# Block 2 with queries, keys and gates features-first, loaded forget sums and joined differential maps

### What does this kernel compute?

```python
# a: 6 heads of 128, b: 6 heads (128 + 64 rotary), c: 4 heads of two maps of 64, values of 128
logf = jax.nn.log_sigmoid((a_f + b_forget[l]).astype(jnp.float32))
cum_logf = jnp.cumsum(logf, axis=1)
a_out = a_out.reshape(Bsz, S, A_DIM) * jax.nn.silu(a_gate)

q = jnp.einsum('bsr,rn->bsn', _rms_norm(b_cq, mla_q_norm_g[l]), w_uq[l])
q = q.reshape(Bsz, S, B_HEADS, B_NOPE + B_ROPE)
kv = jnp.einsum('bsr,rn->bsn', _rms_norm(b_ckv, mla_kv_norm_g[l]), w_ukv[l])
b_out = b_out.reshape(Bsz, S, B_DIM) * jax.nn.silu(b_gate)

# _fox_attention (a)
s = jnp.einsum('bqhd,bkhd->bhqk', q[:, q0:q1], k[:, :q1]).astype(jnp.float32) * scale
decay = cum_t[:, :, q0:q1, None] - cum_t[:, :, None, :q1]
s = jnp.where(_frame_mask(q0, q1), s + decay, -jnp.inf)
# _diff_attention (c)
w = (p1 - lam * p2).astype(v.dtype)
return jnp.einsum('bhqk,bkhd->bqhd', w, v[:, :q1_])

c_out = _rms_norm(c_out, diff_subln_g[l]) * (1.0 - lam_init)
c_out = c_out.reshape(Bsz, S, C_DIM) * jax.nn.silu(c_gate)
mixed = jnp.concatenate([a_out, b_out, c_out], axis=-1)
x = x + jnp.einsum('bsm,md->bsd', mixed, w_out[l])
```

### What does the change do?

In each block 2 layer: queries, keys and the gates of a and b (and the non-rotary queries and the keys of b) are computed with the weight tile stationary and all 256 tokens moving, so that they come out features-first; their rows are scaled by a row of token scales on VectorE. The outputs of a and b come out features-first too, with the softmax weights divided before the transpose rather than the output after. The cumulative forget sums go through DRAM and return as rows on all partitions, in place of a matmul per head. The two maps of a differential head are joined on VectorE, and one transpose and one value product serve both. Of the 27 turns a layer, 5 stay. Loads of the latent weights are cut into up to six column ranges.

```diff
+            for kind, tt, cols, at in [("x", 0, [(W_B, 416)], BCQ), ("x", 0, [(W_B + 416, 416)], BCQ + 416)] + \
+                    [("x", 0, [(W_A + 1536, 388)], AV), ("x", 0, [(W_A + 1924, 386)], AV + 388)] + \
+                    [("x", 4, [(W_A + 512 * i, 512)], (AQ, 6, 4 * i)) for i in range(3)] + \
+                    [("x", 4, [(W_C + 512 * i, 512)], (CQ, 4, 4 * i)) for i in range(2)] + [("x", 0, [(W_C + 1024, 512)], CV)] + \
+                    [("gate", 4, [(W_AG, 512)], (AG, 6, 0)), ("gate", 4, [(W_AG + 512, 256), (W_BG, 256)], (AG, 6, 4)),
+                     ("gate", 4, [(W_BG + 256, 512)], (AG, 6, 8)), ("gate", 0, [(W_CG, 512)], CG)]:
+                x.append(Piece(l, len(x), w, cols, 16, at, kind, tt))
...
+            nope, rot = [(192 * i, P) for i in range(6)], [(192 * i + P, 64) for i in range(6)]
+            key, val = [(T * i, P) for i in range(6)], [(T * i + P, P) for i in range(6)]
+            lat = [Piece(l, None, w_uq_2[l], nope[0:4], 4, 0, "q", 4), Piece(l, None, w_uq_2[l], nope[4:] + rot[0:4], 4, 4, "q", 2, 0),
+                   Piece(l, None, w_uq_2[l], rot[4:], 4, None, "q", 0, 256)] + \
+                  [Piece(l, None, w_ukv_2[l], key[0:4], 2, KVB, "kv", 4),
+                   Piece(l, None, w_ukv_2[l], key[4:] + val[0:2], 2, KVB + 512, "kv", 2, KVB + 768),
+                   Piece(l, None, w_ukv_2[l], val[2:], 2, KVB + 1024, "kv")]
...
+            def term(part, k, start=False, stop=False):
+                bank, o, lh, ll, wh, wl, *stationary = part
+                feat, weight = ((lh, wh), (ll, wh), (lh, wl))[k]
+                return pe.matmul(o, weight, feat, start=start, stop=stop) if stationary else \
+                    pe.matmul(o, feat, weight, start=start, stop=stop)
...
+                if (pc.k, s) in ahead:
+                    ahead[pc.k, s]()
...
+                    for t in range(pc.tt):
+                        w = slice(o + t * P, o + (t + 1) * P)
+                        parts.append((t // 2, PS[:, 2 * b + t // 2, (t % 2) * T:(t % 2 + 1) * T], hh[:, kt, :], hl[:, kt, :],
+                                      WHI[:, w], WLO[:, w], True))
...
+                if pc.kind in ("x", "gate") and pc.tt:
+                    row = RROW.unsqueeze(1).broadcast_to((P, 2, T))
+                    eng.tensor_tensor(dst.rearrange("p (j x) -> p j x", j=2), src.rearrange("p (j x) -> p j x", j=2),
+                                      row, ALU.mult).then_inc(done, 1)
...
+                    piece_sp(eng, pc, {(6, 2): lambda: cum_row_out(eng, l), (7, 0): lambda: cum_row_in(eng, l)})
...
+                if job["form"] == "turned":
+                    eng.matmul(o[:, 0:T], job["v"](0), pt[:, 0:T], start=True, stop=False)
+                    mm = eng.matmul(o[:, P:T], job["v"](1), pt[:, T:3 * P], start=False, stop=True)
+                else:
+                    eng.matmul(o[:, 0:P], pt[:, 0:P], job["v"](0), start=True, stop=True)
+                    eng.matmul(o[:, P:T], pt[:, P:2 * P], job["v"](0), start=True, stop=False)
+                    mm = eng.matmul(o[:, P:T], pt[:, 2 * P:3 * P], job["v"](1), start=False, stop=True)
...
+                if job["form"] in ("turned", "second"):
+                    chain(op)
+                    for hf in range(2):
+                        op = eng.tensor_scalar(blk(PR[b], hf), blk(PR[b], hf), rinv(b, hf), None, ALU.mult)
+                if job["form"] == "second":
+                    chain(op)
+                    for hf in range(2):
+                        op = eng.scalar_tensor_tensor(blk(PR[b], hf), blk(PR[1 - b], hf), rinv(1 - b, hf), blk(PR[b], hf),
+                                                      ALU.mult, ALU.add)
...
-            def pre_pe(i, m):
-                def go(pe, b):
-
-                    ge(pe, S("fx_mask"), m)
-                    row = [LFG[:, h, i:i + 1].broadcast_to((P, P)) for h in range(2)]
-                    pe.matmul(PS[:, 7, 0:T], row[0], CST[:, C_TRI:C_TRI + T], start=True, stop=False)
-                    pe.matmul(PS[:, 7, P:T], row[1], CST[:, C_TRI:C_TRI + P], start=False, stop=True)\
-                      .then_inc(S("fx_cum"), 1)
-                return go
...
+        def cum_row_out(sp, l):
+            sp.wait_ge(S("cum_tmp"), l + 1)
+            for h in range(2):
+                sp.dma_start(cum_dram[l].ap()[:, h * P:(h + 1) * P], CTMP[6 * h:6 * h + 6, :]).then_inc(S("cum_st"), 16)
+
+        def cum_row_in(sp, l):
+            sp.wait_ge(S("cum_st"), 32 * (l + 1))
+            row = cum_dram[l].ap().rearrange("a n -> (a n)").rearrange("(o n) -> o n", o=1)
+            sp.dma_start(AD[:, 3328:4864], row.broadcast_to((P, 6 * T))).then_inc(S("cum_in"), 16)
...
+                at(18, lambda: scale_row(eng, who, l, tally))
+                at(24, lambda: eng.wait_ge(S("osc_row"), l + 1))
+            elif dve:
+                at(20, lambda: scale_row(eng, who, l, tally))
...
-            turns = att2_turns_a()
-            if pe:
-                at(54, lambda: evicted(eng, x[5]))
-                at(78, lambda: evicted(eng, x[8]))
-            for k in range(6):
-                at(54 + k + late, lambda k=k: turn(eng, who, [turns[k]], tally, 7))
...
-            merged = merged2_turns(l)
-            for k, t in enumerate((104, 105, 106, 109, 110, 111)):
-                if pe and t in (104, 109):
-                    at(t, lambda t=t: eng.wait_ge(S("ga_out" if t == 104 else "gb_out"), l + 1))
-                at(t + late, lambda k=k: turn(eng, who, [merged[k]], tally, 7))
...
-            return ([(lambda j, h, i=i: QB[:, h, (2 * i + j) * 192:(2 * i + j) * 192 + P],
-                      tiles(QB, 2 * i * 192, 192, 2), 2, None) for i in range(3)]
-                    + [(lambda j, h, i=i: b2(h, KVB + (2 * i + j) * T), tiles(B2, KVB + 2 * i * T, T, 2), 2, None)
-                       for i in range(3)]
-                    + [(lambda j, h: QR[:, h, j * P:(j + 1) * P], tiles(QR, 0, P, 2), 2, None),
...
+                     e.wait_ge(S("gated2"), 2 * l + 1 + kt // 6) if kt in (0, 6) else None)
```

More of the change, by code:

```diff
@@ L99, in build_program @@
     gate_dram = [nc.dram_tensor(f"gate_row{z}", (KT, P), F32, kind="Internal") for z in range(2)]
+    cum_dram = [nc.dram_tensor(f"cum_row{l}", (6, T), F32, kind="Internal") for l in range(2)]
     ctx = ExitStack()
@@ L238, in build_program @@
         place, g, cc = {}, 0, 0
-        two_loads = set()
+        loads = {}
         for name, slots, chunks in (("w_in", 44, 11), ("w_out", 16, 0), ("w_up", 88, 0), ("w_down", FT, 0)):
@@ L242, in build_program @@
             if name != "w_in":
-                two_loads.update(range(g, g + slots))
+                loads.update((gs, 2) for gs in range(g, g + slots))
             else:
-                two_loads.update(g + i for i, (k, _) in enumerate(HEAD) if len(first_pieces[k].cols) == 2)
+                loads.update((g + i, len(first_pieces[k].cols)) for i, (k, _) in enumerate(HEAD))
                 for k, pc in enumerate(first_pieces):
@@ L252, in build_program @@
                 pc.g0, pc.cn = g, cc
-                if len(pc.cols) == 2:
-                    two_loads.update(range(g, g + pc.spc))
+                loads.update((gs, len(pc.cols)) for gs in range(g, g + pc.spc))
                 g, cc = g + pc.spc, cc + 1
             place[f"w_out_2{l}"] = (g, cc)
-            two_loads.update(range(g, g + 16))
+            loads.update((gs, 2) for gs in range(g, g + 16))
             g += 16
@@ L260, in build_program @@
         for gs in range(g):
-            filled[gs % RAW] += 32 if gs in two_loads else 16
+            filled[gs % RAW] += 16 * loads.get(gs, 1)
             uses.append(filled[gs % RAW])
@@ L290, in three_terms @@
         def three_terms(pe, parts, hi_at, lo_at, first, last):
+            def term(part, k, start=False, stop=False):
[3 more added lines that the diff above has]
+                    pe.matmul(o, feat, weight, start=start, stop=stop)
             pe.wait_ge(S("hi_done"), hi_at)
             seen = set()
[L295 to L298, removed]
+            for part in parts:
+                term(part, 0, start=first and part[0] not in seen)
+                seen.add(part[0])
+                term(part, 1)
             pe.wait_ge(S("lo_done"), lo_at)
             left = [part[0] for part in parts]
-            for bank, o, lh, ll, wh, wl in parts:
-                left.remove(bank)
-                mm = pe.matmul(o, lh, wl, start=False, stop=last and bank not in left)
+            for part in parts:
+                left.remove(part[0])
+                mm = term(part, 2, stop=last and part[0] not in left)
             mm.then_inc(S("mm_done"), 1)
@@ L582, in build_program, with piece_sp @@
         LATH, LATL = (t[:, :].rearrange("p (k t) -> p k t", t=T) for t in (LATHI, LATLO))
-        def piece_sp(sp, pc):
+        def piece_sp(sp, pc, ahead):
             for s in range(pc.spc):
+                if (pc.k, s) in ahead:
+                    ahead[pc.k, s]()
```

(168 more changed lines are left out.)

149 lines of the change are left out of this document (72 added, 77 removed).

### Where does the old version spend its time?

The page is one execution under the profiler, slowest core; times in us unless marked ns, Lnnn a source line. Parts: engine busy times, 40 slices in busy tenths (PEclk is TensorE's granted clock), DMA queues, the critical chain, the costliest instruction groups (busy, mean ns, idle before and its releaser), DMA issues.

```text
span 2223.4 us, 31099 instructions
## 1 busy us (share of the span) xinstructions
PE 2124.9 (96%) x12048; PEld 1863.1 (84%) x12048; DVE 1457.5 (66%) x2156; ACT 1029.3 (46%) x1536; POOL 135.1 (6%) x117
## 2 busy tenths in 40 slices
PE   4889999998999999998999999999989999999997
PEld 4768788777999999997888888888778988888876
DVE  5968998886677577656676665455557655455566
ACT  1234445634444445444454454344555544445454
POOL 0100000022000000000020201000001120000100
PEclk9999999999999999999999999999999999999999
DMA  9979698684777678547556455444444545444543
GB/s 352 387 270 347 231 368 293 219 309 143 237 237 235 194 241 269 177 129 275 189 173 205 150 172 182 146 133 151 152 152 167 193 143 196 140 149 136 170 166 119
DMA packets 244377, 461.17 MB, mean 207 GB/s; under 512 B 14750, under 2 KB 154252, under 8 KB 243724
## 3 DMA queue, kind: packets, MB, share of 16 engines
q1 hardware_dynamic: 244236, 459.22, 60.9%
HBM read 457.05 MB, written 2.12 MB: 207 GB/s over the span
## 4 chain that ended last, share of the span: by engine, by line
PE 82%; DVE 8%; issue 3%; DMA 3%; ACT 2%; SPq 1%; POOL 0%; DVEq 0%; ACTq 0%; POOLq 0%
PE PS L296 18%; PE PS L303 18%; PE PS L298 17%; PE PS L1238 7%; PE PS L1239 7%; PE PS L1243 7%; PE PS L1109 2%; DVE WLO L287 2%; DMA BIG<-w_ada 2%; DVE AD L383 1%; ACT WHI L279 1%; PE PS L1052 1%; DMA AD<-w_ada 1%; PE PS L394 1%; PE PS L1117 1%
## 5 line engine op out<-in xcount | busy, mean ns | idle before, releaser
L287 DVE TENSOR_TENSOR WLO<-RAWT,WHI 128x1024 fp32r<-128x1024 f32 (+5 forms) x694 | 832.3, 1204 | 418.3 <-ACT WHI L279 417.8
L279 ACT ACTIVATE WHI<-RAWT 128x1024 fp32r<-128x1024 f32 (+5 forms) x694 | 691.8, 1015 | 344.5 <-PE PS L1243 204.8
L296 PE MATMUL PS<-WHI,HH 128*128 128x512 f32 (+4 forms) x1944 | 774.1, 398 | 29.9 <-ACT WHI L279 15.4
L298 PE MATMUL PS<-WHI,HLO 128*128 128x512 f32 (+4 forms) x1944 | 753.8, 388 | 0.0
L303 PE MATMUL PS<-WLO,HH 128*128 128x512 f32 (+4 forms) x1944 | 515.8, 387 | 4.1 <-DVE WLO L287 4.1
L296 PEld LDWEIGHTS PS<-WHI,HH 128*128 128x128 f32 x1944 | 368.8, 190 | 107.2 <-issue 19.6
L303 PEld LDWEIGHTS PS<-WLO,HH 128*128 128x128 f32 x1944 | 367.4, 189 | 74.4 <-DVE WLO L287 6.7
L298 PEld LDWEIGHTS PS<-WHI,HLO 128*128 128x128 f32 x1944 | 369.5, 190 | 62.7
L1238 PE MATMUL PS<-HH,WHI 128*128 128x256 f32 x1376 | 331.9, 282 | 8.5 <-POOL HLO L975 4.9
L1239 PE MATMUL PS<-HLO,WHI 128*128 128x256 f32 x1376 | 330.1, 281 | 0.0
L1238 PEld LDWEIGHTS PS<-HH,WHI 128*128 128x128 f32 x1376 | 261.8, 190 | 10.5 <-POOL HLO L975 6.7
(11 more groups left out here) (283 smaller groups left out, 1628.2 us busy)
## 6 DMA issues: line engine op xcount, KB each, us to landing
RAWT<-w_up SPq DMA_DIRECT2D x168, 512.0 KB, 4.8
AD<-w_ada SPq DMA_DIRECT2D x152, 512.0 KB, 6.1
RAWT<-w_in SPq DMA_DIRECT2D x72, 1024.0 KB, 5.2
RAWT<-w_out SPq DMA_DIRECT2D x96, 512.0 KB, 4.2
RAWT<-w_down SPq DMA_DIRECT2D x86, 512.0 KB, 4.7
RAWT<-w_in SPq DMA_DIRECT2D x40, 924.0 KB, 4.9
BIG<-w_ada SPq DMA_DIRECT2D x40, 512.0 KB, 10.3
RAWT<-w_in SPq DMA_DIRECT2D x16, 832.0 KB, 4.6
```

The costliest lines, as they stand in the source:

```text
L279: act.activation(WHI[:, (q % HL) * GR:(q % HL) * GR + size], r, ACT.Copy).then_inc(S("hi_done"), 1)
L287: dve.tensor_tensor(WLO[:, (q % HL) * GR:(q % HL) * GR + size], r, h.bitcast(F32), ALU.subtract)\
L296: pe.matmul(o, lh, wh, start=first and bank not in seen, stop=False)
L298: pe.matmul(o, ll, wh, start=False, stop=False)
```

### How long did it take before?

| | before |
|---|---|
| median of 3 runs | 2220.54 us |
| profiled execution | 2225.18 us, span 2223.4 us |
| TensorE busy | 2124.9 us (96%) |
| VectorE / ScalarE / GpSimd busy | 66% / 46% / 6% |
| DMA | 461.17 MB, mean 207 GB/s |
| chain that ended last | PE 82%, DVE 8%, issue 3%, DMA 3%, ACT 2% |

### Did it help?

The edit saved 1.7% of the run time.

The kernel after takes 2179.95 us, the median of 4 runs (2176.96 to 2184.32), against 2218.53 us of before beside it (2212.93 to 2221.94). The ratio is 0.9828, 95% interval 0.981 to 0.9846: 1.7% faster, 38.6 us between the medians.

What follows compares the result with a forecast made beforehand. The prediction took block 2 to be bound by TensorE: 2220.5 us less 34 us of TensorE work and 3 us of idle time, plus 4 us of waits, gives 2187 us, range 2168 to 2206.

Steps and rivals of the forecast that it cites:

- TensorE bounds block 2, so only its work counts: Block 2: TensorE never idles in full weight products, so TensorE work taken out counts while other engines stay ahead.
- The turned products cost the same: Block 2 features-first products: 256-column matmuls at 0.113 us, 0.225 us for the work of a 512-column one at 0.223 us.
- 44 turns at 0.43 us, 19 us: Block 2, TensorE: 22 of 27 turns a layer go, each four transposes taking 0.43 us; 9.5 us a layer saved.
- Joined maps, 7.3 us: Block 2, each layer: four value products of 0.66 us and four softmax-weight turns of 0.25 us go, saving 3.6 us.
- Forget sums, 8 us: Block 2, each layer: six forget-sum products of about 0.66 us each leave TensorE, saving 4.0 us.
- 3 us of idle time at the ends of the layers go with the output turns: Layer ends: some of TensorE's 3.2 us idle around the first layer's end may go; 3 us saved for both layers.
- 4 us lost to the drained weight ring and the cut loads: Sync queue: waiting for forget sums drains the four-slot ring, and latent loads become short rows; 2 us a layer allowed.

Runs made afterwards that it cites:

- maps apart: Kernel after, but each map of a differential head has its own weight turn and value product again: 2192.74 us, ratio to before 0.9873.
- turns back: Kernel after plus bare transposes of 22 turns a layer on TensorE, which nobody waits for or evicts: 2208.64 us, ratio to before 0.9932.
- sums back: Kernel after, but forget sums made by two matmuls a head again, without the DRAM trip and its two waits: 2190.38 us, ratio to before 0.9869.
- all three: Kernel after with bare transposes of 22 turns a layer, forget sums per head by matmuls and separate maps together: 2217.09 us, ratio to before 0.9983.

### Why was the prediction right, and where it was off?

The prediction was 2187 us (2168 to 2206), faster; measured were 2179.95 us. The main cause of the gain is TensorE work that stood between the weight products and is no longer done. In block 2 TensorE spends 33.7 us less on it, of a stretch that is 36.7 us shorter. Giving all of it back, with the features-first products kept, brought the kernel to 2217.1 us, 0.17% below before.

- *TensorE bounds block 2, so only its work counts.* Right. Before, TensorE idled 13.5 us of the 928.5 us of block 2, and over most of its first layer VectorE was busy 53% and ScalarE 46%. Two of the three stretches that were read for it (850 and 1100 us) lie in block 1, but block 2 bears it out. Bare transposes that no engine waits for lengthened the stretch by 17.5 us when they were put back alone (the median by 29 us, the rest of it in block 1).
- *The turned products cost the same.* Right: the weight products of the stretch take 788.6 us before and 786.0 us after. 256 columns start 0.11 to 0.12 us apart, 512 columns 0.23 us. Some luck was in the reading: the 0.113 us of 256 columns came from one stretch of the up-projection of block 1 (444 matmuls in 50 us), and another stretch of the same loop in the same trace has 427, 0.117 us. The Trainium skill, on the page "TensorE: Matmul & The Clock Gate" under "Back-to-back issue gap", puts the gap of an isolated matmul at the higher clock at the columns over 2.4 plus 2.5 ns, by which 256 columns are estimated at 109 ns and 512 at 216 ns. The traces are a little above that, with 113 to 118 ns and 229 ns. The Trainium skill's figure there of 131 ns sustained at 512 columns does not hold here; the measured 229 ns decides.
- *44 turns at 0.43 us, 19 us.* Right in kind and a little too large: 17.0 us, 0.39 us a turn. The turn that was read for it stood ahead of a value product; others run 0.36 us.
- *Joined maps, 7.3 us.* Right in kind and too small: 8.8 us in the comparison. With the maps apart again value products and weight turns took 8.0 us more, and the kernel 2192.7 us.
- *Forget sums, 8 us.* Right: 7.9 us. With the sums made by matmuls again they took 7.8 us, and the kernel 2190.4 us.
- *3 us of idle time at the ends of the layers go with the output turns.* Missed: the waits there went from 9.1 to 9.0 us, and the idle time of the whole stretch from 13.5 to 12.6 us. At the end of the first layer TensorE waits 3.7 us still, for a weight's high part from ScalarE and then the low part of the output product's stationary side from VectorE, though the output turns ahead of them are gone.
- *4 us lost to the drained weight ring and the cut loads.* Missed too: nothing was lost. The sync queue did wait, 23.1 us for the forget sums in the first layer and 23.8 us in the second, and a split on ScalarE then waited 4.26 us for its load. But TensorE had no idle time in the first layer between 1280 and 1610 us, nor in the second before its end: the loaded slots and split weights ahead of it covered the gap, and the split that waited was still ready 4.2 us before its use. With the sums made by matmuls again and the trip left out, the same split was 8.7 us ahead, and TensorE's idle time in the stretch was 1.6 us less; that sits at the end of the second layer (a wait of 1.0 us in place of 2.6), where the kernel with the maps apart, which keeps the trip, shows it as well.

These two misses nearly cancel (3 us expected to go, 4 us expected to come), and so do the turns, 2 us too large, and the joined maps, 1.5 us too small: that the sum came so close is in part luck. Block 2 gained 36.7 us where the prediction's sum was 33 us. The difference is 4 us of waits that did not come and 2.6 us of products, which had been set equal, less 2.1 us of idle time that did not go and 0.7 us for the new scale row and the turn of the sums. What remains between the 36.7 us of the stretch and the 38.6 us of the medians is less than the spread of the runs, and block 1, which the change leaves alone, can differ by more than that (last section).

### What carries over to other kernels?

Where one engine has no idle time, price a change by that engine's start-to-start times of what is taken out; here such terms were put at 34 us and measured 33.7 us. A product that comes out in the orientation its consumer needs saves the transposes, here 17.0 us, even though it costs the same itself. A wait put into a load queue is harmless as long as what is already loaded and prepared lasts longer than the wait. Judge it by how far ahead of its use the late work is still ready (here 4.2 us, where it had been 8.7 us), not by how long the queue waited (23 us).

### What did the runs show that was not expected?

The up-projection of block 1, which neither the change nor any experiment edits, did not keep one length. From first to last start it took 497.6 us in the profile of before, 491.0 us after, 504.4 us with the turns back, 497.4 us with the sums back, 489.8 us with the maps apart and 496.5 us with all three. TensorE's idle time in it, about 5 us for GpSimd and 4 us without a releaser, is alike in all of them. What differs is the pace of its 256-column matmuls, at a granted clock of 1.00. Two stretches of the same loop in three traces, before, after and with the turns back (the second stretch of before has 444 matmuls):

```profile
600.00:650.00 50.00, 50.00 (x427) 50.00 (x426) 35.49 (x42) 23.55 (x28) 2.03 (x2) 1.00 0.72 231
```

```profile
600.00:650.00 50.00, 50.00 (x444) 50.00 (x443) 35.15 (x42) 25.64 (x33) 2.04 (x2) 1.00 0.75 243
850.00:900.00 50.00, 50.00 (x443) 50.00 (x442) 37.23 (x43) 25.33 (x33) 2.03 (x2) 1.00 0.73 237
```

```profile
600.00:650.00 50.00, 50.00 (x427) 50.00 (x426) 35.48 (x42) 23.61 (x28) 2.03 (x2) 1.00 0.72 231
850.00:900.00 50.00, 50.00 (x427) 50.00 (x426) 37.65 (x48) 22.63 (x27) 2.03 (x2) 1.00 0.76 247
```

In all six traces these two stretches have either 443 to 444 matmuls, 0.113 us each, or 426 to 427, 0.117 us each, and nothing in between. The six lengths go with it: where both stretches have the faster pace the loop took 490 to 491 us (after, maps apart), where one of them has it 496 to 498 us (before, sums back, all three), and where neither has it 504 us (turns back). What picks the pace is open, and with one trace a kernel so is whether it belongs to the kernel or to the run. It moves a whole-kernel time by up to 15 us, so terms of a few us were read from the stretch that the edit touches.
